# Feed-forward of a decoder layer: the convolution of a group's last tile in three steps between rows of sums

### What does this kernel compute?

```python
up = rmsnorm(x, lw['norm_ffn']) @ lw['w_up']                      # 1024 -> 2 * 2816
up_ext = jnp.concatenate([ffn_prev.astype(up.dtype), up], axis=1)  # two tokens of history
g, val = jnp.split(causal_dwconv(up_ext, lw['ffn_dw'], lw['ffn_db']), 2, axis=-1)   # width 3
x = x + (jax.nn.silu(g) * val) @ lw['w_down']                     # 2816 -> 1024
```

### Which lines change?

`conv` gets a list of parts: part 0 is the wait for ACT and the two multiply-adds for w(1), with the wait for them; part 1 the two for w(0); part 2, for odd q, the product with its two waits. All other calls run the three parts in one. `down` now does one row m. In the loop, conv(g + 1, 3) is called part by part, behind rows 0, 1 and 2 of the sums.

```diff
-        def conv(g, q):
+        def conv(g, q, parts=(0, 1, 2)):
...
-            dve.wait_ge(f_c, 6 + 12 * g + 3 * q + 3)
...
+            for part in parts:
+                if part == 0:
+                    dve.wait_ge(f_c, 6 + 12 * g + 3 * q + 3)
+                if part < 2:
+                    j = 1 - part
+                    dve.scalar_tensor_tensor(out=y_[:, 0:S], in0=e[:, j:j + S], scalar=w(j), in1=y_[:, 0:S], op0=ALU.mult, op1=ALU.add)
+                    ins = dve.scalar_tensor_tensor(out=y_[:, S:T], in0=cf[:, :, j, bass.ds(tile, 1)].rearrange("p b a -> p (b a)"),
+                                                   scalar=w(j), in1=y_[:, S:T], op0=ALU.mult, op1=ALU.add)
+                    if part == 0:
+                        self_.link(ins)
+                    else:
+                        ins.then_inc(cv, 1)
+                elif q % 2:
+                    dve.wait_ge(cv, 4 * g + q + 1)
+                    dve.wait_ge(slu, 2 * g + q // 2 + 1)
+                    dve.tensor_tensor(y_[:, :], uy[q - 1][:, :], y_[:, :], ALU.mult).then_inc(prd, 1)
...
                 for q in range(3):
                     conv(g + 1, q)
-                down(g, 0, unit0)
-                conv(g + 1, 3)
-                down(g, 1, unit0)
+                for m in range(KT):
+                    down(g, m, unit0)
+                    if m < 3:
+                        conv(g + 1, 3, (m,))
```

More of the change, by code:

```diff
@@ L1600, in _, with down @@
+        def down(g, m, unit0):
+            for c in range(3):
+                n = 3 * m + c
+                cols = slice(c * CH, (c + 1) * CH)
+                dve.wait_ge(g_done, unit0 + n + 1)
+                dve.wait_ge(res_c, 6 + 48 + 24 * g + n)
+                dve.tensor_tensor(xT[:, m, cols], xT[:, m, cols], ps[:, DOWN_BANKS[n % 5], 0:CH], ALU.add).then_inc(res_c, 1)
         for q in range(4):
```

### What did one profiled run look like?

One profiled execution on the slowest core, in us unless ns is written; L12 is line 12 of the kernel. 1 busy time (PEld: TensorE's weight loads), 2 busy tenths in 40 slices (PEclk: granted clock), 3 DMA queues, 4 the chain that ended last, 5 costly groups with the idle time before them and its releaser, 6 DMA issues.

```text
span 1948.0 us, 28640 instructions
## 1 busy us (share of the span) xinstructions
PE 1678.0 (86%) x10223; PEld 1515.8 (78%) x10223; DVE 1135.4 (58%) x1988; ACT 604.1 (31%) x1242; POOL 547.9 (28%) x343
## 2 busy tenths in 40 slices
PE   6978696997998287889688699999999999999988
PEld 6967596996373154589667599999999999999987
DVE  6367889999984555523741754453453463463365
ACT  6345555311230465411251343112112122122122
POOL 1230232223000154323101134434334334334340
PEclk8999898998598689899895899999999999999999
DMA  7311021321363100031003111111111111111112
GB/s 235 81 49 33 22 76 42 100 65 32 95 179 87 65 2 1 1 131 43 11 1 110 31 33 55 33 45 46 43 44 44 44 44 44 44 44 45 44 47 92
DMA packets 138891, 111.15 MB, mean 57 GB/s; under 512 B 12340, under 2 KB 120108, under 8 KB 138498
## 3 DMA queue, kind: packets, MB, share of 16 engines
q1 hardware_dynamic: 128469, 102.71, 17.5%
q10 hardware_dynamic: 10301, 6.73, 1.2%
HBM read 94.08 MB, written 16.00 MB: 57 GB/s over the span
## 4 chain that ended last, share of the span: by engine, by line
PE 68%; DVE 15%; issue 7%; ACT 5%; DMA 2%; SPq 1%; POOL 1%; DVEq 1%; ACTq 0%; POOLq 0%
PE ps L1651 41%; PE ps L1705 10%; PE ps L1643 4%; DVE hits L1328 2%; PE ps L1666 2%; PE ps L1961 2%; PE ps L1884 1%; DVE logits L1497 1%; DVE up_conv L1580 1%; PE ps L1910 1%; DVE sc L1287 1%; DVE up_conv L1579 1%; DVE logits L1494 1%; PE ps L1862 1%; PE ps L1847 1%
## 5 line engine op out<-in xcount | busy, mean ns | idle before, releaser
L690 POOL TENSOR_SCALAR w_hi<-w_raw 128x1024 fp32r<-128x1024 f32 (+1 forms) x107 | 118.3, 1105 | 980.3 <-PE ps L1651 513.6
L1651 PE MATMUL ps<-h_hi,w_hi 128*128 128x344 f32 x1200 | 385.1, 321 | 7.5 <-DVE xT L1598 3.4
L1651 PE MATMUL ps<-h_lo,w_hi 128*128 128x344 f32 x1200 | 384.0, 320 | 0.0
L1651 PE MATMUL ps<-h_hi,w_lo 128*128 128x344 f32 x1200 | 383.9, 320 | 0.0
L692 POOL TENSOR_TENSOR w_lo<-w_raw,w_hi 128x1024 fp32r<-128x1024 f32 (+1 forms) x107 | 283.9, 2653 | 8.9
L1651 PEld LDWEIGHTS ps<-h_hi,w_hi 128*128 128x128 f32 x1200 | 225.9, 188 | 9.2 <-DVE xT L1598 4.6
L1651 PEld LDWEIGHTS ps<-h_hi,w_lo 128*128 128x128 f32 x1200 | 226.1, 188 | 0.0
L1579 DVE SCALAR_TENSOR_TENSOR up_conv<-up,fw,up_conv 128x1024 f32<-128x1024 f32 x44 | 72.9, 1656 | 262.5 <-ACT upl L1150 262.5
L1651 PEld LDWEIGHTS ps<-h_lo,w_hi 128*128 128x128 f32 x1200 | 225.9, 188 | 0.0
L1651 PE MATMUL ps<-g_hi,w_hi 128*128 128x344 f32 x528 | 179.1, 339 | 34.7 <-DVE xT L1598 34.7
L1598 DVE TENSOR_TENSOR xT<-xT,ps 128x344 f32<-128x344 f32 x240 | 122.9, 512 | 146.6 <-PE ps L1651 144.5
(11 more groups left out here) (343 smaller groups left out, 2895.1 us busy)
## 6 DMA issues: line engine op xcount, KB each, us to landing
w_raw<-in_w_up SPq DMA_DIRECT2D x44, 512.0 KB, 3.9
w_raw<-in_w_in SPq DMA_DIRECT2D x24, 512.0 KB, 3.9
w_raw<-in_w_down SPq DMA_DIRECT2D x22, 512.0 KB, 3.6
s_k_page<-in_cache_k SPq DMA_DIRECT2D x32, 256.0 KB, 2.9
s_v_pages<-in_cache_v SPq DMA_DIRECT2D x32, 256.0 KB, 3.0
xT<-x_spill SPq DMA_DIRECT2D x1, 4128.0 KB, 12.3
x_tok<-in_x_prompt SPq DMA_DIRECT2D x8, 512.0 KB, 7.2
x_spill<-x_raw SPq DMA_DIRECT2D x16, 256.0 KB, 2.8
```

What stands on the lines that cost most here:

```text
L690: pool.tensor_scalar(view(wh), view(wr), 1.0, 0.0, ALU.mult, ALU.add).then_inc(w_hi, 1)
L1651: mm = pe.matmul(out, view(w)[:, k, m0:m0 + m], x(k), start=(k == 0 and q == 0), stop=(k == ktiles - 1 and q == 2))
```

### How long did it take before?

| | us |
|---|---|
| median of 3 runs | 1949.12 |
| lowest, highest | 1948.37, 1955.09 |
| the profiled execution's own time | 1949.85 |
| its span in the trace | 1948.0 |
| PE busy in the span | 1678.0 |
| DVE busy | 1135.4 |
| ACT busy | 604.1 |
| POOL busy | 547.9 |

### What was expected?

TensorE was taken to be bound by ten down-projection waits on VectorE's convolution and the low clock behind them: 36.1 + 21.8 = 57.9 us off 1949.85 gives 1892 us, range 1886 to 1906.

### Faster or slower?

Faster: a run takes 2.8% less time than it did.

| | before | changed |
|---|---|---|
| median, us | 1948.74 (4 runs) | 1894.35 (4 runs) |
| lowest to highest | 1945.17 to 1955.09 | 1891.62 to 1898.34 |
| the profiled execution's own time | 1949.85 | 1892.08 |
| its span | 1948.0 | 1890.3 |

The ratio is 0.9719, with a 95% interval of 0.9686 to 0.9752: the change makes the kernel 2.8% faster. 1892 us had been forecast, with a range of 1886 to 1906.

What follows compares the result with a forecast made beforehand.

Steps and rivals of the forecast that it cites:

- The wait and its reserve: Down-projections: TensorE waits only for a sum's lateness beyond 2.97 us; ten waits, 36.1 us in all, would go.
- The prediction's price without them: Down-projections: without the run-ahead of five banks, each convolution step would show 1.3 to 1.8 us.
- The steps' durations: VectorE's convolution behind sums 2, 5 and 8: 0.22 + 1.57, 1.55, and 1.23 + 0.1 us.
- Sum 9: Sum into xT behind the third convolution step: ends 1.80 us late, inside the reserve of 2.97.
- The second step: VectorE's convolution operations for w(0), between sums 5 and 6: charged 1.55 us.
- The product: Third convolution step on VectorE, between sums 8 and 9: 1.23 us plus 0.1 for its waits.
- the rival of POOL's turn: First step waits out POOL's whole turn, 4.17 us: 1.2 us per group, 12 in all, 1904 us; chance 0.05.
- The clock: Down-projections after the wait: TensorE's clock returns to 1.00 once the wait goes, saving 21.8 us over ten stretches.
- the sum: Whole kernel: 36.1 us of waits plus 21.8 of clock, 57.9 us off 1949.85, giving 1892 us.
- The rival that it falls anyway: Down-projections: bank rounds or loop pauses still lower the clock; only 36.1 us saved, 1914 us; chance 0.07.
- The slower rival: Behind sums 2, 5 and 8: three short waits, each with a clock fall, 42 us more, 1992 us; chance 0.02.
- the pause at the return: TensorE idle about 1 us where the loop returns, four times: expected to stay; 1888 us if it went.

Runs made afterwards that it cites:

- early, uncut: Changed kernel with the last tile's whole convolution in one piece behind row 0 of the sums: 1902.62 us, ratio 0.9767.
- the cut in the middle: Changed kernel with the three convolution parts behind rows 3, 4 and 5: 1910.42 us; with TensorE's loop unrolled, 1899.64 us.
- written out: Changed kernel with TensorE's loop unrolled on that engine alone: 1892.74 us, ratio 0.9703; the same edit was also made to other runs.

### Why was the prediction right?

**The wait and its reserve.** The model was that TensorE waits for what a sum is late beyond 2.97 us. It holds in every run: nothing is waited for in the changed kernel, 0.91 to 0.94 us where sum 3 comes 3.86 us late (early, uncut: sum 2 starts at 1283.95 there, so sum 3 would end undelayed at 1285.41, and it starts at 1288.76 and ends at 1289.27; 3.86 - 2.97 = 0.89), 0.76 to 0.79 where sum 12 comes 3.70 us late (the cut in the middle: sum 11 starts at 1287.30, sum 12 would end undelayed at 1288.76 and ends at 1292.46; 3.70 - 2.97 = 0.73), and three waits once the reserve is nearly nothing. That the five banks are the cover is shown by the run with two, where the same three steps cost 28.5 us of loop time (689.7 against 661.2, both written out). The prediction's price without them, 1.3 to 1.8 us per step, was too high: the waits are 1.0 to 1.1, 0.7 and 0.5 us. The steps were charged high, and a wait shifts the units behind it, so the lateness of one step is not paid again at the next.

**The steps' durations** were charged a little high, which only added to the reserve. Sum 9 was to be 1.80 us late and was 1.08: undelayed it would have ended seven units behind sum 2, at 1278.29 + 0.51 + 7 x 0.945 = 1285.41, and it ended at 1285.98 + 0.51 = 1286.49. The second step was charged 1.55 us from a row behind which the product waits for its own convolution; a sum does not wait for that, and it took 1283.32 - 1281.99 = 1.33. The product took 1.14 from start to next start, against 1.33 charged. For the same reason the rival of POOL's turn was priced too high: 1.2 us in three waits per group, of which the cut in the middle showed the first alone, 0.8. In the changed kernel that turn costs 0.1 us.

**The clock** came back with the wait, as forecast, but it gives back about 20 us and not the 21.8 of the sum. The sum charged length x (1 - clock), as if a matmul took twice as long at the lower clock. Two matmuls of the kernel before, 17 steps apart, while the clock was low behind the wait of the earlier trace rows:

```profile
1302.92 0.49 PE L1651 MATMUL ps<-g_lo,w_hi 128*128 128x344 f32 x1
...
1307.79 0.49 PE L1651 MATMUL ps<-g_hi,w_hi 128*128 128x344 f32 x1
```

A step there is 0.2865 us against 0.1575, 1.82 times as long, so 1 us at the lower clock loses 0.45 us and not 0.5: 21.8 x 0.9 = 19.6, an estimate from these rows. The rival that it falls anyway is refuted by 649 us at 1.00 with the same rounds through five banks. So the Trainium skill's section on psum-queue depth-cycling ("TensorE: Matmul & The Clock Gate") does not apply to this kernel. The slower rival (three short waits, each with its fall) is refuted by the two banks: thirty such waits of 0.5 to 1.1 us and no fall behind one.

**The sum** agrees with the profiles to 0.1 us, in part by luck. The loop time fell by 56.0 us, and its four pauses are 0.8 longer (4.9 against 4.1), so the ten interruptions gave back 56.8 where the sum said 57.9: 36.0 of waits, about 20 of clock and about 1 of delayed matmuls behind the waits. Three things that the sum left out make up the rest. The clock did not fall behind the wait ahead of the loop this time (1.00 against 0.59 over 4.20 us), which saves 1.6 us up to the first matmul of g_hi. The feed-forward began 1.2 us earlier (1138.99 against 1140.22). The end behind the last matmul of g_hi took 1.1 us more (16.7 against 15.6). 56.0 + 1.6 + 1.2 - 1.1 = 57.7, the difference of the spans.

**What the prediction left open** was the pause at the return. It stayed, as stated, and it is the return itself: written out, it is gone.

### What carries over to other kernels?

An engine that both drains the matmuls' banks and does other work may be late by a fixed reserve: banks x unit time, less the time from a unit's start to the end of its drain. Cut the other work into pieces that each fit that reserve, and put drains between them; one piece that made a drain 6.35 us late against a reserve of 2.97 cost 3.4 us each time and, through the clock, about 2 more. Look at what the other engines do at the new place: the same operation took 0.22 us beside an idle POOL and 2.36 beside its split.

### What was not expected of the hardware?

- **The clock after a wait is not settled by the wait's length.** In the loop it never fell behind waits or pauses of up to 1.5 us (in the changed kernel, the early uncut one, the short waits of the cut in the middle and of two banks). Behind waits of 2.0 us it fell five times of nine in one execution; behind the wait of 2.4 us ahead of the loop (idle 2.3), the same in all ten profiled executions, four times (0.72 over the next 6 us) and six times not (1.00); behind the pauses of 2.7 to 3.2 us at the returns (the cut in the middle, two banks) four times of eight; behind 3.4 us and more it fell ten times of ten in the kernel before. Where the difference lies was not tried.
- **A matmul that resumes after a wait delays the next by 0.1 us** at the full clock.
- **The return of the loop costs TensorE 1.0 to 3.2 us**, and it goes with the fetch of one block of instructions. The profile's DMA view shows that block (the queue, packets, MB, share) between 1296.0 and 1297.6 in the changed kernel, whose last matmul before the return was issued at 1297.68 and whose next at 1299.34:

```profile
q8 instruction: 1, 0.02, 5.1%
```

With the cut in the middle the last matmul was issued at 1299.11; none was fetched between 1297.0 and 1299.1, and one between 1299.1 and 1300.6:

```profile
q8 instruction: 1, 0.02, 5.1%
```

The traces show the same at all twelve returns of these two runs and of the two banks with the loop: the next matmul starts 2.7 to 3.2 us after the fetch starts and 1.7 to 1.9 us after it ends. What differs is the fetch's start: 1.5 us ahead of the last matmul in the changed kernel, 0.0 to 0.3 us behind it in the other two, so nothing of the 3 us is hidden there. Why it starts late is argued and not shown: sum 18, which the last unit needs, ends 3.0 us before that unit in the changed kernel (1293.91 and 1296.89) and 0.3 us before it with the cut in the middle (1297.98 and 1298.31), so TensorE's queue seems unable to run ahead to the return. That the pause belongs to the return is shown by writing the loop out.
